# Row transposes of keys, cached keys and values inside the last projection units of a hybrid encoder step

## The chip, the cores and the metric

One core of one Trainium2 chip runs the whole program. The metric is device time in microseconds (us) from start to end of one execution, as a median over several executions. The engines of the core work beside each other and wait for each other through semaphores: TensorE (PE, matrix products and transposes), VectorE (DVE), ScalarE (ACT), GpSimd (POOL) and SyncE (SP, which issues the weight loads). Each engine runs its own instructions strictly in the order in which they are written.

## What is computed

One inference step of a two-layer encoder trunk for 576 rows: 512 rows of a prompt and 64 of a sample, model width 1024, float32. Per layer: a half-step SwiGLU network, a token mixing, a cross-attention into 256 memory tokens, and a second SwiGLU network. The change lies in the token mixing:

```
sb_q, sb_k, sb_v, cv_b, cv_c, cv_h, hg_q, hg_f, hg_i, hg_g = split(h @ w_in)
sb_out = stick_breaking_attention(sb_q, concat(cached k, sb_k), concat(cached v, sb_v))
conv_out = cv_b * causal_short_conv(cv_c * cv_h)
o_hg = rmsnorm(hgrn2_recurrence(hg_q, hg_f, hg_i)) * silu(hg_g)
x = x + rmsnorm(concat(sb_out, conv_out, o_hg) @ w_out)
```

Outputs are, beside the rows themselves, the keys and values `sb_k` and `sb_v` of each row in row order.

## The kernel before

**Layout.** Activations lie feature-major: 128 features on the partitions, 576 rows along them. Every product of full precision is made of three products of split numbers: weights `raw` are loaded by SP, ACT copies them rounded to `w_hi` (line 923), DVE subtracts to get `w_lo` (line 1312), and PE multiplies high by high, low by high, high by low (line 373). One such tile of 128 output features is a *unit* (`unit`, eight k-steps of six matmuls). Three weight buffers go round: the load of unit u is issued when unit u-3 is done. `upcoming(u)` is the split of unit u, a step in ACT's order and one in DVE's. DVE empties each unit from PSUM (line 1614, `proj`, semaphore `tile_e`).

**The projection.** 26 units (m = 0 to 25), in an order that ends with four tiles of queries, four of keys (units 18 to 21) and four of values (units 22 to 25). Work of the recurrence stands between the k-steps of these units: `beside[k]` names what PE does ahead of k-step k. The last of the recurrence's chunks stands in unit 21, `head_squares` in unit 22 (U_NORM), and DVE's head norms in three pieces after units 23 (U_HEAD), 24 and 25. Unit 25 also holds the attention scores of jobs 0 and 1.

**The attention.** The stick-breaking attention is a list of 14 jobs (`SB_JOBS`): per pair of heads, jobs A, B (1024 columns each) and C (512), and two jobs S for the sample's rows (640). For job n PE makes `scores(n)`, ACT makes `keep(n)` and `take(n)` (sigmoids of both signs), DVE makes `weights(n)` (a reversed scan, line 1671, and a product, line 1675), PE turns them (`turn`, line 657), ACT copies them (`turned`), PE multiplies by the values (`attend`, line 682). The buffers of most steps are double, that of `take` is single. `group_hi` and `group_lo` split each finished pair of heads into high and low parts for the output projection.

Ahead of the jobs, when all units are done, PE transposes the values of five blocks of rows (`v_rows`, line 693, four transposes each) and DVE copies them (line 1658). Between the first jobs PE transposes the cached keys (two times four, line 710) and the keys of five blocks (five times four, line 705), `k_out`, with ACT's copies between `turned` and `keep`; the cached keys are needed for the scores of the jobs S, the other ones only for the output.

**POOL's order.** After the recurrence POOL waits for the convolution's input, issues four stores of the convolution's state (pieces of 4 bytes, lines 1835 and 1836), then the loads of cached keys and values, the stores of the recurrence's state, the memsets of the rows `reset_a` and `reset_b` that the scans use, and later the stores of keys and values. The memory tokens (`mtok`, line 1862) are loaded when the attention is done; ACT squares them and takes the root (lines 1187, 1190) ahead of the output projection's first step, and their normed rows are transposed by PE after output units 1 to 4 (line 756).

## Time and profile before

| | us |
|---|---|
| median of 3 runs | 2872.01 |
| lowest and highest run | 2867.66, 2873.49 |
| profiled execution, whole time | 2870.57 |
| profiled execution, span of the trace | 2868.7 |

The profile is of one execution. Times in it are us from the start of the span. Busy time counts instructions, not waits; the matmuls' ends are modelled. The clock is the share of TensorE's full speed that was granted in a stretch. An idle time in square brackets stands ahead of an instruction, with the engine, the tile and the line of what ended it.

### The profile page before, as it was taken

Reading aid. Unit: us, or ns where it says so; the run is one execution under the profiler, and the core shown is the slowest. Engines: PE = TensorE matmul, PEld = TensorE weight load, DVE = VectorE, ACT = ScalarE, POOL = GpSimd, SP = SyncE. Lnnn points to the kernel's source line nnn. Section 1 sums busy time; section 2 is a strip of 40 time slices with the busy share of each in tenths; the row PEclk is TensorE's granted clock in tenths of the full one; section 3 lists DMA queues with packets and bytes.
Section 4 is the critical chain, followed back from the end, with each engine's and each line's share of the span. In section 5 each row is a group of like instructions: output and inputs, shape, how many; then the busy total and the mean of one; then the engine's idle time right before and its main releaser. Section 6 shows DMA issues by size and latency. Waiting matters only on the chain.

```text
span 2868.7 us, 44246 instructions
## 1 busy us (share of the span) xinstructions
PE 2788.5 (97%) x18986; PEld 2593.2 (90%) x18986; DVE 1492.8 (52%) x2041; ACT 1062.4 (37%) x1549; POOL 106.4 (4%) x122
## 2 busy tenths in 40 slices
PE   8999999998999999999999999999989999999997
PEld 7999999996888889999999999999868888999996
DVE  5555326747564465552365552366476446555423
ACT  4333324325453343332343332342164434333322
POOL 0000000001100100000000000000101001000000
PEclk9999999999999999999999999999989999999998
DMA  4222322212333222223222223222223322222321
GB/s 113 80 81 87 89 81 68 67 53 79 99 108 102 61 67 82 86 86 88 76 69 85 80 86 89 75 68 62 81 69 105 89 89 64 84 80 85 90 81 64
DMA packets 420862, 232.97 MB, mean 81 GB/s; under 512 B 7092, under 2 KB 415704, under 8 KB 420728
## 3 DMA queue, kind: packets, MB, share of 16 engines
q1 hardware_dynamic: 414544, 210.33, 25.2%
q0 software_dynamic: 5952, 20.59, 2.2%
q8 instruction: 105, 1.72, 0.2%
q14 instruction: 29, 0.24, 0.0%
q10 hardware_dynamic: 232, 0.08, 0.0%
HBM read 219.44 MB, written 11.54 MB: 81 GB/s over the span
## 4 chain that ended last, share of the span: by engine, by line
PE 87%; DVE 7%; ACT 3%; DMA 1%; issue 1%; ACTq 0%; POOL 0%; DVEq 0%; POOLq 0%
PE PS L385 36%; PE PS L373 19%; PE PS L387 18%; PE PS L360 4%; PE PS L347 2%; PE PS L824 1%; DVE w_lo L1312 1%; DVE y_two L1360 1%; PE PS L543 1%; DVE x L1369 1%; PE PS L851 1%; DMA raw<-in_w_out_dram 1%; DVE h_two L1320 1%; DVE at_w L1671 1%; ACT w_hi L923 1%
## 5 line engine op out<-in xcount | busy, mean ns | idle before, releaser
L385 PE MATMUL PS<-h_two,w_hi 128*128 128x288 f32 (+2 forms) x4032 | 925.3, 338 | 3.0 <-DVE gt L1391 3.0
L1312 DVE TENSOR_TENSOR w_lo<-raw,w_hi 128x1024 fp32r<-128x1024 f32 (+1 forms) x372 | 490.3, 1318 | 677.0 <-ACT w_hi L923 673.0
L923 ACT ACTIVATE w_hi<-raw 128x1024 fp32r<-128x1024 f32 (+1 forms) x372 | 413.6, 1112 | 622.6 <-DMA raw<-in_ffn_down_dram 268.6
L385 PEld LDWEIGHTS PS<-h_two,w_hi 128*128 128x128 f32 x4032 | 604.2, 188 | 3.7 <-issue 3.7
L387 PE MATMUL PS<-h_two,w_lo 128*128 128x288 f32 x2688 | 571.1, 294 | 0.0
L387 PEld LDWEIGHTS PS<-h_two,w_lo 128*128 128x128 f32 x2688 | 474.2, 189 | 58.6
L385 PE MATMUL PS<-a_two,w_hi 128*128 128x288 f32 (+2 forms) x1848 | 423.9, 338 | 0.0
L373 PE MATMUL PS<-h_two,w_hi 128*128 128x288 f32 x2048 | 376.4, 299 | 2.8 <-DVE proj L1614 1.8
L373 PEld LDWEIGHTS PS<-h_two,w_hi 128*128 128x128 f32 x2048 | 304.1, 189 | 8.1 <-issue 3.7
L385 PEld LDWEIGHTS PS<-a_two,w_hi 128*128 128x128 f32 x1848 | 277.0, 188 | 0.0
L387 PE MATMUL PS<-a_two,w_lo 128*128 128x288 f32 x1232 | 261.6, 294 | 0.0
L387 PEld LDWEIGHTS PS<-a_two,w_lo 128*128 128x128 f32 x1232 | 217.3, 189 | 26.9
L373 PE MATMUL PS<-h_two,w_lo 128*128 128x288 f32 x1024 | 218.9, 295 | 0.0
L931 ACT ACTIVATE sq<-PS 128x576 f32<-128x576 f32 x168 | 109.6, 652 | 222.6 <-PE PS L387 222.6
L373 PEld LDWEIGHTS PS<-h_two,w_lo 128*128 128x128 f32 x1024 | 164.7, 188 | 0.0
L1008 ACT ACTIVATE a_two<-ut 128x576 f32 (+1 forms) x88 | 60.4, 686 | 229.2 <-DVE ut L1404 229.2
L1818 POOL TENSOR_TENSOR acc<-acc,sq 128x576 f32<-128x576 f32 x48 | 69.6, 1451 | 1865.5 <-ACT sq L955 1677.4
L360 PE MATMUL PS<-h_two,w_hi 128*128 128x288 f32 x384 | 112.1, 349 | 8.8 <-DVE h_two L1320 5.7
L1001 ACT ACTIVATE sg<-gt 128x576 f32<-128x576 f32 x88 | 60.4, 686 | 144.9 <-DVE gt L1388 138.1
L1407 DVE TENSOR_TENSOR a_two<-ut,a_two 128x576 f32 (+1 forms) x88 | 66.7, 758 | 87.8 <-ACT a_two L1008 87.8
L1341 DVE TENSOR_TENSOR ut<-PS,sq 128x576 f32<-128x576 f32 x84 | 63.6, 757 | 66.5 <-ACT sq L931 66.5
L1614 DVE SCALAR_TENSOR_TENSOR proj<-PS,rinv 128x576 f32<-128x576 f32 x52 | 39.2, 757 | 112.9 <-PE PS L373 112.6
(311 smaller groups left out, 3441.5 us busy)
## 6 DMA issues: line engine op xcount, KB each, us to landing
raw<-in_ffn_gu_dram SPq DMA_DIRECT2D x176, 512.0 KB, 3.8
raw<-in_ffn_down_dram SPq DMA_DIRECT2D x64, 704.0 KB, 4.6
raw<-in_w_in_dram SPq DMA_DIRECT2D x52, 512.0 KB, 3.8
raw<-in_w_out_dram SPq DMA_DIRECT2D x16, 512.0 KB, 4.0
raw<-in_w_mk_dram SPq DMA_DIRECT2D x16, 512.0 KB, 4.0
raw<-in_w_mv_dram SPq DMA_DIRECT2D x16, 512.0 KB, 4.0
raw<-in_w_mq_dram SPq DMA_DIRECT2D x16, 512.0 KB, 4.0
raw<-in_w_mo_dram SPq DMA_DIRECT2D x16, 512.0 KB, 4.0
```

Of the source, the lines that this page charges most:

```text
L360: m = mm(PL[slot][:, h, 0:HT], wt(ws)(a, k), (hi, lo)[b][:, k0 + k, HALF[h]], start=(first and n == 0), stop=(last and n == 2))
L373: m = mm(PL[slot][:, h, 0:HT], wt(ws)(a, k), (hi, lo)[b][:, k0 + k, HALF[h]], start=(first and n == 0), stop=(last and n == 3 * kt - 1))
L385: mm(PW[slot][:, j, 0:c1 - c0], wt(ws)(0, k), row[:, c0:c1], start=begin, stop=end and j == 2, skip_group_check=True)
L387: m = mm(PW[slot][:, j, 0:HT], wt(ws)(1, k), row[:, HALF[j]], start=False, stop=end, skip_group_check=True)
L923: A(whi(c % NW, slice(0, words)), rawu(c % NW, slice(0, words)), ACT.Copy).then_inc(whi_r, 1)
L931: A(to, flat(PS[:, 3 + 3 * slot:5 + 3 * slot, :])[:, HT:HT + T], ACT.Copy).then_inc(part_r, 1)
L1001: A(sg[:, :], gt[:, :], ACT.Silu).then_inc(sg_r, 1)
L1008: A(a_hi[:, at, :], ut[:, :].rearrange("p (o t) -> p o t", o=1), ACT.Copy).then_inc(ahi_r, 1)
L1312: TT(wlo(c % NW, w_), rawu(c % NW, w_), f32(whi(c % NW, w_)), ALU.subtract).then_inc(wlo_r, 1)
L1341: return TT(halves(out), PW[slot][:, 0:2, 0:HT], halves(part), ALU.add)
L1407: TT(a_lo[:, at, :], ut[:, :].rearrange(o1, o=1), f32(a_hi[:, at, :]), ALU.subtract).then_inc(alo_r, 1)
L1818: nc.gpsimd.tensor_tensor(acc[:, :], acc[:, :], sq[:, m % 2, :], ALU.add).then_inc(acc_r, 1)
```

## The change

- Ten groups of four transposes (list `LATE`: cached keys C, blocks of keys K, value tiles V) stand between the k-steps of units 23, 24 and 25, in four PSUM banks, each copied by ACT. The values are now transposed by feature tile (four blocks of rows at once) instead of by block; the fourth tile (the last unit's) and the sample's 64 rows are left for after the units, and ACT copies them.
- `keep(n+2)` stands ahead of `take(n+1)` in ACT's order. The key copies are gone from it.
- `head_squares` stands at k=3 instead of k=6; the Ln/Exp on its result and DVE's head norms stand ahead of the unit they shared an iteration with. The split of output unit 1 is moved from unit 25 to near the end of the attention.
- POOL issues the loads of cached keys and values first, with a semaphore of their own for the keys, then the memset of `reset_a`, then the convolution's stores; the memory tokens are loaded in the middle of the attention, as soon as the tiles that they overwrite are used up, and squared by ACT at job 11. Their root comes from Ln, Exp and a Newton step on DVE instead of a square root and a reciprocal.
- The first output unit waits for the heads' parts pair by pair (at k = 0, 2 and 3) instead of for all at k = 0. The stores of keys are three instead of two.

```diff
+LATE = [("C", 0, U_HEAD, 4, 0), ("C", 1, U_HEAD, 5, 1), ("K", 0, U_HEAD, 6, 2), ("V", 0, U_HEAD, 7, 3),
+        ("K", 1, U_HEAD + 1, 1, 0), ("K", 2, U_HEAD + 1, 3, 1), ("V", 1, U_HEAD + 1, 5, 2), ("K", 3, U_HEAD + 1, 7, 3),
+        ("K", 4, U_HEAD + 2, 1, 0), ("V", 2, U_HEAD + 2, 3, 2)]
+NLATE = len(LATE)
...
@@ -590,11 +596,35 @@
                             m = mm(PX[j][:, h, 0:HT], bones, hE[:, j, h * HT:(h + 1) * HT], start=True, stop=True)
                     m.then_inc(oms_d, 1)
 
+                def late(j):
+
+                    kind, n, _, _, bank = LATE[j]
+                    if j == 0:
+                        pe.wait_ge(hu_r, l + 1)
+                    former = [b for b in range(j) if LATE[b][4] == bank]
+                    if former:
+                        pe.wait_ge(late_e, NLATE * l + former[-1] + 1)
+                    if kind == "C":
+                        pe.wait_ge(kc_l, 16 * (l + 1))
+                    if kind == "V":
+                        pe.wait_ge(tile_e, t + NIN - 4 + n + 1)
+                    for q in range(4):
+                        if kind == "C":
+                            m = nc.tensor.transpose(BK[bank][:, q * P:(q + 1) * P], kpast_tok[:, q % 2, (2 * n + q // 2) * P:(2 * n + q // 2 + 1) * P], ident)
+                        elif kind == "K":
+                            m = nc.tensor.transpose(BK[bank][0:rows(n), q * P:(q + 1) * P], proj[:, K0 + q, n * P:n * P + rows(n)], ident)
+                        else:
+                            m = nc.tensor.transpose(BK[bank][:, q * P:(q + 1) * P], proj[:, V0 + n, q * P:(q + 1) * P], ident)
+                    m.then_inc(late_d, 1)
+
                 def scores(n):
 
                     kind, q = SB_JOBS[n]
                     if n >= 2:
                         pe.wait_ge(take_r, NB * l + n - 1)
+                    else:
+
+                        pe.wait_ge(late_e, NLATE * l + NLATE - 1 + n)
...
                     elif m == U_NORM:
-                        beside[6] = head_squares
-                    elif m == NIN - 1:
-                        pe.wait_ge(hu_r, l + 1)
+                        beside[3] = head_squares
+                    for j, job in enumerate(LATE):
+                        if job[2] == m:
+                            beside[job[3]] = lambda j=j: late(j)
+                    if m == NIN - 1:
                         beside[5] = lambda: scores(0)
                         beside[7] = lambda: scores(1)
                     pe.wait_ge(tile_e, t + m - 1)
...
+                    if n == 0:
+                        pe.wait_ge(vt_e, 2 * (l + 1))
+                        pe.wait_ge(cache_l, 16 * (l + 1))
...
-                def attended():
-
-                    pe.wait_ge(avhi_r, NG * (l + 1))
-                    pe.wait_ge(avlo_r, NG * (l + 1))
+                def attended(q):
+
+                    pe.wait_ge(avhi_r, NG * l + max(3, q + 2))
+                    pe.wait_ge(avlo_r, NG * l + max(3, q + 2))
 
                 for m in range(KD - 1):
                     pe.wait_ge(tile_e, t + m - 1)
 
-                    unit(a + m, m % 2, (a + m) % NW, mix_hi, mix_lo, middle={0: attended} if m == 0 else None,
+                    unit(a + m, m % 2, (a + m) % NW, mix_hi, mix_lo,
+                         middle={q: lambda q=q: attended(q) for q in (0, 2, 3)} if m == 0 else None,
                          order=(4, 5, 6, 7, 0, 1, 2, 3) if m == 0 else None)
...
+                def late(j):
+
+                    kind, n, _, _, bank = LATE[j]
+                    act.wait_ge(late_d, NLATE * l + j + 1)
+                    if kind == "C":
+                        ins = A(kpast[:, 2 * n:2 * n + 2, :], BK[bank].rearrange("p (q t) -> p q t", q=2), ACT.Copy)
+                    elif kind == "K":
+                        to = k_rows[2][0:DEC, :] if n == NCH else k_rows[n // 2][:, n % 2, :]
+                        ins = A(to, BK[bank][0:rows(n), :], ACT.Copy)
+                    else:
+                        ins = A(vtok[:, 0:NCH, n * P:(n + 1) * P], BK[bank].rearrange("p (b f) -> p b f", b=NCH), ACT.Copy)
+                    ins.then_inc(late_e, 1)
+
                 for m in range(NIN):
-                    if m:
+                    if m == U_NORM:
+                        act.wait_ge(oms_d, l + 1)
+                        for j in range(2):
+                            ins = A(halves(hE[:, j, :]), PX[j][:, :, 0:HT], ACT.Ln, scale=1.0 / HD, bias=eps)
+                        link(ins)
+                        A(hE[:, :, :], hE[:, :, :], ACT.Exp, scale=-0.5).then_inc(ors_r, 1)
+                    if m == U_HEAD + 1:
+                        late(4)
+                        late(5)
+                    if 0 < m < NIN - 1:
                         upcoming(a + m + 2)
+                    if m == U_HEAD:
+                        for j in range(4):
+                            late(j)
+                    if m == U_HEAD + 1:
+                        late(6)
+                        late(7)
+                    if m == NIN - 1:
+                        late(8)
+                        late(9)
...
                 keep(0)
                 take(0)
                 keep(1)
+                act.wait_ge(vt_d, 2 * l + 1)
+                A(vtok[:, 0:NCH, 3 * P:4 * P], BK[7].rearrange("p (b f) -> p b f", b=NCH), ACT.Copy).then_inc(vt_e, 1)
+                act.wait_ge(vt_d, 2 * l + 2)
+                A(vtok[0:DEC, NCH, :], BK[6][0:DEC, :], ACT.Copy).then_inc(vt_e, 1)
                 for n in range(NB):
+                    if n + 2 < NB:
+                        keep(n + 2)
                     if n + 1 < NB:
                         take(n + 1)
                     turned(n)
-                    if n < 4:
-                        k_out(2 * n)
-                    if n + 2 < NB:
-                        keep(n + 2)
-                    if n < 3:
-                        k_out(2 * n + 1)
                     if n - 1 in SB_ENDS:
                         group_hi(SB_ENDS.index(n - 1))
                     if n == 3:
@@ -1177,18 +1200,22 @@
                     if n == 4:
                         act.wait_ge(hgo_r, l + 1)
                         A(mix_hi[:, 6:8, :], ot[:, :, :], ACT.Copy).then_inc(hghi, 1)
+                    if n == 11:
+                        act.wait_ge(mem_l, 16 * (l + 1))
+                        for b in range(2):
+                            A(msq[:, b, :], mtok[:, b, :], ACT.Square, accum_out=mss[:, b:b + 1]).then_inc(mss_r, 1)
+                    if n == 12:
+                        upcoming(unit_base(l, "OUT") + 1)
                 group_hi(NG - 1)
 
                 a = unit_base(l, "OUT")
                 pn = 4 * l + 1
+                nc.scalar.preload_act_table_set("natural_log_exp_and_others")
+                act.wait_ge(mss_r, 2 * (l + 1))
+                link(A(mroot, mss, ACT.Ln, scale=1.0 / D, bias=eps))
+                A(mroot, mroot, ACT.Exp, scale=-0.5).then_inc(mrs_r, 1)
+                act.wait_ge(kout_s, 48 * (l + 1))
                 act.wait_ge(mixst_s, 64 * (l + 1))
-                act.wait_ge(mem_l, 16 * (l + 1))
-                for b in range(2):
-                    A(mk_s[:, 4 * b:4 * b + 4, :].rearrange("p k n -> p (k n)"), mtok[:, b, :], ACT.Square,
-                      accum_out=mss[:, b:b + 1]).then_inc(mss_r, 1)
-                act.wait_ge(mss_r, 2 * (l + 1))
-                A(mss, mss, ACT.Sqrt, scale=1.0 / D, bias=eps).then_inc(mrs_r, 1)
-                nc.scalar.preload_act_table_set("natural_log_exp_and_others")
...
+                    if m == U_NORM:
+                        v.wait_ge(ors_r, l + 1)
+                        for j in range(2):
+                            ins = STT(halves(bT[:, j, :]), PX[j][:, :, 0:HT], HD * EPS, halves(hE[:, j, :]), ALU.add, ALU.mult)
+                        ins.then_inc(hu_r, 1)
+                    if 0 <= m - U_HEAD < 3:
+                        head_norm(m - U_HEAD)
                     v.wait_ge(unit_d, a + m + 1)
                     place_ = IN_PLACE[m]
                     STT(halves(proj[:, place_, :]), PL[m % 2][:, :, 0:HT], 0.125 if Q0 <= place_ < Q0 + 4 else 1.0, halves(rinv[:, :]),
                         ALU.mult, ALU.mult).then_inc(tile_e, 1)
-                    if m:
+                    if 0 < m < NIN - 1:
...
+                    if n < 2:
+                        v.wait_ge(reset_r, 2 * l + n + 1)
...
-                for b in range(NXA):
-                    v_rows(b)
-                v.wait_ge(reset_r, l + 1)
                 for n in range(NB):
                     weights(n)
                     if n - 2 in SB_ENDS:
                         group_lo(SB_ENDS.index(n - 2))
-                    if n == 11:
+                    if n == 7:
                         v.wait_ge(cvhi, l + 1)
                         v.wait_ge(mixst_s, 64 * (l + 1))
                         for c in range(2):
                             TT(mix_lo[:, 4 + c, :], proj[:, H0 + c, :], f32(mix_hi[:, 4 + c, :]), ALU.subtract).then_inc(mixlo_r, 1)
                     if n == 6:
                         head_norm(4)
+                upcoming(unit_base(l, "OUT") + 1)
                 group_lo(NG - 1)
...
+                dma(kpast_tok[:, :, :], i["cache_sb_k"][l, 0].rearrange("(b p) h d -> p b (h d)", p=P)).then_inc(kc_l, 16)
+                dma(vpast[:, :, :], i["cache_sb_v"][l, 0].rearrange("(b p) h d -> p b (h d)", p=P)).then_inc(cache_l, 16)
+                dma(o["hg_p"][l, 0].rearrange("(j e) k v -> (e k) j v", j=2), st_p[:, :, :]).then_inc(hst_s, 16)
+                dma(o["hg_s"][l, 0].rearrange("(j e) k v -> (e k) j v", j=2), st_s[:, :, :]).then_inc(hst_s, 16)
+
+                def reset_row(row, ones_at):
+
+                    c0 = 0
+                    for c in (*ones_at, 1024):
+                        ins = nc.gpsimd.memset(row[:, c0:c], 0.0)
+                        if c < 1024:
+                            nc.gpsimd.memset(row[:, c:c + 1], 1.0)
+                        c0 = c + 1
+                    return ins
+
+                reset_row(reset_a, (511,))
                 pool.wait_ge(cu_r, 2 * (l + 1))
                 for c in range(2):
                     with nc.allow_non_contiguous_dma(reason="two rows of the convolution's state, feature-major"):
                         dma(o["conv_p"][l, 0][:, c * P:(c + 1) * P].rearrange("r p -> p r"), proj[:, C0 + c, SEQ - 2:SEQ]).then_inc(mixst_s, 16)
                         dma(o["conv_s"][l, 0][:, c * P:(c + 1) * P].rearrange("r p -> p r"), proj[:, C0 + c, T - 2:T]).then_inc(mixst_s, 16)
-                dma(kpast_tok[:, :, :], i["cache_sb_k"][l, 0].rearrange("(b p) h d -> p b (h d)", p=P)).then_inc(cache_l, 16)
-                dma(vpast[:, :, :], i["cache_sb_v"][l, 0].rearrange("(b p) h d -> p b (h d)", p=P)).then_inc(cache_l, 16)
-                dma(o["hg_p"][l, 0].rearrange("(j e) k v -> (e k) j v", j=2), st_p[:, :, :]).then_inc(hst_s, 16)
-                dma(o["hg_s"][l, 0].rearrange("(j e) k v -> (e k) j v", j=2), st_s[:, :, :]).then_inc(hst_s, 16)
                 pool.wait_ge(unit_d, unit_base(l, "OUT"))
-                for row, ones_at in ((reset_a, (511,)), (reset_b, (383, 511, 895))):
-                    c0 = 0
-                    for c in (*ones_at, 1024):
-                        nc.gpsimd.memset(row[:, c0:c], 0.0)
-                        if c < 1024:
-                            nc.gpsimd.memset(row[:, c:c + 1], 1.0)
-                        c0 = c + 1
                 nc.gpsimd.memset(at_w[0][:, 1024:1025], 0.0)
                 nc.gpsimd.memset(at_w[1][:, 1024:1025], 0.0).then_inc(reset_r, 1)
-                pool.wait_ge(kr2_e, 7 * (l + 1))
-                dma(o["sb_k_p"][l, 0].rearrange("(b p) h d -> p b (h d)", p=P), ktok[:, 0:NCH, :]).then_inc(kout_s, 16)
-                dma(o["sb_k_s"][l, 0].rearrange("p h d -> p (h d)"), ktok[0:DEC, NCH, :]).then_inc(kout_s, 16)
-                pool.wait_ge(vt_e, NXA * (l + 1))
+                reset_row(reset_b, (383, 511, 895)).then_inc(reset_r, 1)
+                pool.wait_ge(mixlo_r, 4 * (l + 1))
+                dma(mtok[:, :, :], i["mem_prompt"][0].rearrange("(b p) d -> p b d", p=P)).then_inc(mem_l, 16)
+                pool.wait_ge(late_e, NLATE * (l + 1))
+                k_out = o["sb_k_p"][l, 0].rearrange("(b p) h d -> p b (h d)", p=P)
+                for b in range(2):
+                    dma(k_out[:, 2 * b:2 * b + 2, :], k_rows[b][:, :, :]).then_inc(kout_s, 16)
+                dma(o["sb_k_s"][l, 0].rearrange("p h d -> p (h d)"), k_rows[2][0:DEC, :]).then_inc(kout_s, 16)
+                pool.wait_ge(vt_e, 2 * (l + 1))
                 dma(o["sb_v_p"][l, 0].rearrange("(b p) h d -> p b (h d)", p=P), vtok[:, 0:NCH, :]).then_inc(y_s, 16)
                 dma(o["sb_v_s"][l, 0].rearrange("p h d -> p (h d)"), vtok[0:DEC, NCH, :]).then_inc(y_s, 16)
 
@@ -1859,7 +1893,6 @@
                 pool.wait_ge(avhi_r, NG * (l + 1))
                 pool.wait_ge(mixlo_r, 4 * (l + 1))
                 pool.wait_ge(y_s, 48 * l + 32)
-                dma(mtok[:, :, :], i["mem_prompt"][0].rearrange("(b p) d -> p b d", p=P)).then_inc(mem_l, 16)
```

## Rows read from the trace of the kernel before

**Rows 1.** The page, busy time, share of the span and instructions by engine.
```profile
PE 2788.5 (97%) x18986; PEld 2593.2 (90%) x18986; DVE 1492.8 (52%) x2041; ACT 1062.4 (37%) x1549; POOL 106.4 (4%) x122
```

**Rows 2.** Stretches: start:end, length, busy per engine, granted clock, DMA share, GB/s.
```profile
674.37:728.04 53.67, 44.06 (x418) 31.80 (x418) 44.58 (x37) 37.75 (x53) 2.65 (x4) 0.90 0.14 45
2085.74:2136.85 51.11, 42.66 (x408) 30.98 (x410) 44.67 (x37) 37.02 (x53) 2.62 (x4) 0.90 0.14 47
650.00:656.00 6.00, 6.00 (x47) 6.00 (x46) 5.59 (x8) 0.00 (x0) 2.93 (x5) 1.00 0.12 22
...
668.60:688.00 19.40, 14.29 (x76) 10.89 (x76) 14.61 (x14) 9.85 (x13) 0.00 (x0) 0.65 0.02 7
...
720.00:730.00 10.00, 5.70 (x68) 4.69 (x68) 7.97 (x8) 5.25 (x7) 0.00 (x0) 1.00 0.00 1
...
2134.45:2141.35 6.90, 6.90 (x52) 5.74 (x52) 2.37 (x3) 2.20 (x3) 0.00 (x0) 0.56 0.01 2
```

**Rows 3.** Timeline of PE, layer 0: start, length, engine, line, operation, [idle before].
```profile
665.43 0.43 PE L373 MATMUL PS<-h_two,w_hi 128*128 128x288 f32 x2
...
669.11 4.07 PE L693 MATMUL PS<-cst,proj 128*128 128x128 f32 x20 [3.25 <-DVE proj L1614]
...
677.95 1.97 PE L657 MATMUL PS<-cst,at_w 128*128 128x128 f32 x8 [2.49 <-DVE at_w L1675]
...
725.64 1.09 PE L657 MATMUL PS<-cst,at_w 128*128 128x128 f32 x8 [3.12 <-DVE at_w L1675]
...
730.14 0.54 PE L373 MATMUL PS<-mix_hi,w_hi 128*128 128x288 f32 x2
...
743.09 0.66 PE L756 MATMUL PS<-cst,mtok 128*128 128x128 f32 x4
745.48 0.50 PE L373 MATMUL PS<-mix_hi,w_hi 128*128 128x288 f32 x2 [1.73 <-DVE w_lo L1312]
```

**Rows 4.** The same of layer 1: projection's end, first and third output unit.
```profile
2076.28 0.43 PE L373 MATMUL PS<-h_two,w_hi 128*128 128x288 f32 x2
...
2141.35 0.54 PE L373 MATMUL PS<-mix_hi,w_hi 128*128 128x288 f32 x2
...
2156.56 0.51 PE L373 MATMUL PS<-mix_hi,w_hi 128*128 128x288 f32 x2 [1.71 <-DVE w_lo L1312]
```

**Rows 5.** Chain that ended last (start, length, what), and DVE's timeline in units 21, 22.
```profile
650.33 12.74 DMA raw<-in_w_out_dram
...
634.36 0.29 DVE L1565 TENSOR_TENSOR ot<-ot,PS 128x128 f32<-128x128 f32 x1
...
643.95 0.76 DVE L1614 SCALAR_TENSOR_TENSOR proj<-PS,rinv 128x576 f32<-128x576 f32 x1 [6.44 <-PE PS L373]
```

**Rows 6.** Timelines of ACT and DVE at the first jobs of layer 0.
```profile
670.19 1.02 ACT L1116 ACTIVATE at_k<-PS 128x1024 f32<-128x1024 f32 x1
...
680.87 0.59 ACT L1146 ACTIVATE kpast<-PS 128x512 f32<-128x512 f32 x1
...
689.14 2.29 DVE L1671 TENSOR_TENSOR_SCAN at_w<-at_k,reset_a 128x1024 f32<-128x1024 f32 x1 [4.59 <-ACT at_k L1116]
```

**Rows 7.** PE where four transposes stand between two k-steps of another unit.
```profile
837.45 0.42 PE L373 MATMUL PS<-h_two,w_hi 128*128 128x288 f32 x2
837.71 0.60 PE L810 MATMUL PS<-cst,mtok 128*128 128x128 f32 x4
838.06 0.51 PE L373 MATMUL PS<-h_two,w_hi 128*128 128x288 f32 x2
838.41 0.42 PE L373 MATMUL PS<-h_two,w_lo 128*128 128x288 f32 x2
```

**Rows 8.** DMA issues: out<-in, queue, count, KB each, median us to landing.
```profile
raw<-in_w_in_dram SPq DMA_DIRECT2D x52, 512.0 KB, 3.8
...
mtok<-in_mem_prompt_dram POOLq DMA_DIRECT2D x2, 1024.0 KB, 5.3
...
kpast_tok<-in_cache_sb_k_dram POOLq DMA_DIRECT2D x2, 512.0 KB, 12.4
```

More of the change, by code:

```diff
@@ L714, in _ @@
[L714 to L718 removed]
+                pe.wait_ge(tile_e, t + NIN)
+                for b in range(NCH):
+                    m = nc.tensor.transpose(BK[7][:, b * P:(b + 1) * P], proj[:, V0 + 3, b * P:(b + 1) * P], ident)
+                m.then_inc(vt_d, 1)
+                for q in range(4):
+                    m = nc.tensor.transpose(BK[6][0:DEC, q * P:(q + 1) * P], proj[:, V0 + q, SEQ:T], ident)
```

77 lines of the change are left out of this document (13 added, 64 removed).

## The prediction

> **What bounds the kernel now.** I read the page first [rows 1]: TensorE (PE) is busy 97% of the span, so nearly everything that shortens the kernel must either take PE work away or close a hole in PE's stream. Then the stretches [rows 2]: the change lives in one place per layer, from the end of the input projection (665.86 in layer 0, 2076.71 in layer 1, the ends of the last projection matmuls in [rows 3, 4]) to the output projection. In the loop there PE is not the bound: from the first scan to the end of the last weights, VectorE (DVE) works 44.58 of 53.67 us in layer 0 and 44.67 of 51.11 in layer 1 [rows 2], the same work twice, with 9.1 and 6.4 us of stalls. Third, PE in order of time [rows 3]: after the projection it idles 3.25 us for DVE's last `proj` tile, does 20 value transposes, and reaches the first `turn` only at 677.95, 12.1 us after the projection; its output projection starts at 730.14, and there its third unit (745.48) waits 1.73 us for weights that were split late. Fourth, who made DVE late: the chain [rows 5] holds 12.74 us of the load of the first output unit, since DVE's split of it stands ahead of the head norms and of the last tile. Last, the clock [rows 2]: 0.65 on the mean between 668.6 and 688, after that idle time, and 1.00 from 720 to 730; in the tail of layer 1 0.56. Those are full (2.4 GHz) and half speed (1.2) mixed.
>
> **The change part by part.** I call E the end of the last projection unit, E' the same end afterwards, w(n) the end of DVE's weights of job n.
>
> *Transposes into the units.* Ten groups of four 128x128 transposes now stand inside units 23 to 25. What one costs there is shown by a like insertion [rows 7]: the four start at 837.71, the next matmul at 838.06 (0.35), and that matmul pair takes 0.35 to its next where 0.27 is usual (837.45 to 837.71 is 0.26). So 0.44 each, 4.4 us a layer. Bounds: 0.35 from the first part alone; 0.60 if nothing of the four overlaps with what follows (their listed time, [rows 7]); 0.8 at the half clock, which is 4.07 us over five groups of four [rows 3]. I take 0.44, the row with the same surroundings and clock. E' = E + 4.4.
>
> *What hides the copies.* ACT makes ten copies of 0.59 us [rows 6] in these units, where it mostly waits for loads, and the PSUM banks are used again only after two or three other insertions. The head norms and the Ln/Exp move ahead of the unit they shared; `head_squares` goes from k=6 to k=3, three k-steps of 0.8 us sooner, and what follows is due a unit later. I cost these at nothing; without that cover it would be DVE's 2.9 us of head norm.
>
> *POOL's queue.* The loads of cached keys and values now go ahead of the four convolution stores instead of behind them and no longer wait for the convolution. The last chunk's output is added by 634.7, unit 23 starts at 643.9 [rows 5], and the first insertion is due four k-steps of 0.8 later, 647.1; so 12.4 us are there, just the time that the load needs now with the stores ahead of it [rows 8]; a load of twice the size takes 5.3 [rows 8]. I take no wait; the bound is the 12.4, again about zero. Behind the stores stand only memsets of DVE's reset rows, 0.1 us of which fall after E'.
>
> *Late loads.* From 650 to 656 the DMA engines carry 22 GB/s [rows 2], while the convolution stores are out, and the load of output unit 0 takes 12.74 [rows 5] instead of 3.8 [rows 8]. The stores stay at the same moment. The load starts 1.8 us later (unit 24's start is 643.9 + 6.45 + 4x0.44 = 652.1) and no longer shares the engines with 1.1 MB of cache loads, so I estimate its landing at 9 us after its start, about 661: the engines come free of the stores near 657, and 3.8 us of load follow. This now matters in a new place: ACT's split of that unit stands ahead of the copies of insertions 6 and 7, and PE's insertion 9 (k=3 of unit 25, due at 652.1 + 11.0) waits for copy 6. Landing plus split 1.06 plus copy 0.59 must be under 11.0: landing under 9.3. I take 0; the upper bound, with 12.74, is a PE wait of 3.4.
>
> *Start of the loop.* DVE's last tile is no longer behind split or head norm, ACT has its table loaded before E', so `keep(0)` runs at once: 1.02 us [rows 6], scan(0) from E' + 1.15. The five value copies (3.1 us of DVE) are gone; PE has 8 transposes left, inside that wait. w(0) = E' + 4.7 instead of E + 12.0.
>
> *The loop.* DVE's work stays 44.6, in jobs of 3.45 us (1024 columns), 1.85 (512) and 2.3 (sample). Its old stalls stood mostly where `keep` came late: 4.59 us ahead of the scan at 689.14 [rows 6], when PE ran at half clock and ACT had the key copies between. Those go. New is ACT's order, `keep(n+2)` ahead of `take(n+1)`: after a short job DVE finishes its next scan while `take` is still queued behind a `keep` that waits for PE. Walking the queues with the durations above I get waits for `take` at jobs 3 (1.35 us), 6 (1.05), 11 (0.7) and 13 (0.4, the memory tokens' squares stand ahead of it): 3.5 us. w(13) = 1.15 + 44.6 + 3.5 = E' + 49.2. Bounds: no stall, or the old 9.1. Then turn, copy and attend of the last job take 2.1 now (728.04 to 730.14) and some 2.8 then, since a split of 1.06 stands between two copies. The output unit starts at E' + 52.0.
>
> *The output projection.* The pairwise wait is worth nothing: even now PE reaches k=0 four k-steps after the start, when the last low part is done. But unit 1's weights, the memory load and its squares now come early, and the square root's two table loads (2.6 us) shrink to one. So the third unit starts 12.95 (two units, 730.14 to 743.09) plus 0.35 after the first: E' + 65.3. Now it is E + 79.62 and E + 79.85 [rows 3, 4].
>
> *Sum.* Layer 0: 65.3 + 4.4 - 79.62 = -9.9. Layer 1: -10.15. Together -20 against the profiled execution's 2870.57 (span 2868.7), so 2850.5. The median of the runs, 2872.01, lies 1.4 above that execution: I say 2852.
>
> *A rule that speaks against it.* The clock stands at 1.00 in 720 to 730 with PE busy only 57% [rows 2]. The Trainium skill, TensorE: Matmul & The Clock Gate, section "A second HAM failure mode: psum-queue depth-cycling", says that short idle times between groups of matmuls can by themselves make the clock swing between half and full. By this rule taking transposes out of the loop, which leaves it emptier, could cost clock; the row speaks against it for the steady loop, and the price is that of the first rival.
>
> **The rivals.**
> (a) *Half clock at the start of the loop.* PE still waits some 1.0, 1.7 and 1.2 us within the first 8 us. For: it ran at half speed here, after idle times of 3.25 [rows 3]. Against: an idle time of 3.12 in the middle (725.64, [rows 3]) left it at full speed; in layer 1's tail, also after 3.1, it fell (0.56 [rows 2]). Price: turn, scores and attend each twice as long for three jobs, of which 0.9 + 1.5 + 0.3 = 2.7 us reach DVE. 2857.
> (b) *The new wait inside unit 25.* If the output load needs 12.4 us or more after its issue, PE stands for 3.1 or longer at insertion 9, and the clock falls inside a projection unit: 3.4 of waiting, five k-steps of 0.8 at half speed (+4.0), the scores of jobs 0 and 1 (+2.9), and the slow start (+2.7) make 13.0 against the 10.0 gained: +3.0 a layer, 2878, slower. For: 12.74 is what this load takes now. Against: its companions are gone. Between 9.3 and 12.4 it costs only the wait, up to 3.1 a layer (2858).
> (c) *The stalls stay.* If the loop keeps 9.1 and 6.4 us of stalls under the new ACT order and the insertions cost 0.8 each, layer 0 ends at 1.15 + 44.6 + 9.1 + 2.8 - 64.3 + 8.1 - 2.0 = -0.5 and layer 1 at -3.6: 2868, no difference. Against: the stalls have named causes that go.
>
> **How the numbers follow.** Forecast 0.70 (2846 to 2858, short waits in unit 25 among it), (a) 0.16, (b) with the clock falling 0.06, (c) 0.08. The range goes from no loop stalls and insertions of 0.35 (-8.8) to 2865: (a) and a 3.1 us wait together (+11.6) and some more for insertions of 0.60. A measurement here tells apart about 0.2%, 5.7 us: faster is the forecast and (a), 0.86; same is (c), 0.08; slower is (b), 0.06.
>
> **What would show it.** In the profile after: E' 4.4 us later than E; PE's stretch from E' to the first output matmul 52 us (64.3 before); first `turn` 4.8 us after E'; DVE busy 44.6 in a loop of some 48; no idle time ahead of the third output unit; clock 1.00 after E'. Wrong would be a PE wait for an ACT copy in units 23 to 25, a clock under 0.9 in the loop, or DVE waits for `take` above 6 us a layer.

## The result and the profile after

| | before | after |
|---|---|---|
| median of 6 runs each, us | 2870.74 (2867.53 to 2873.49) | 2856.52 (2851.68 to 2859.60) |
| ratio, 95% interval | | 0.9947 (0.9937 to 0.9957) |
| profiled execution, us (span) | 2870.57 (2868.7) | 2856.87 (2854.0) |

By the ratio the change takes 15.2 us off; the forecast was 2852, some 20 off, with a range of 2843 to 2865. So the sign and the place were right, and about a quarter of the forecast gain is missing. The page's row of the engines, which answers [rows 1], shows only 5 us less TensorE time: the change closed holes.

```profile
PE 2783.2 (98%) x18986; PEld 2587.9 (91%) x18986; DVE 1487.0 (52%) x2035; ACT 1064.2 (37%) x1559; POOL 106.8 (4%) x124
```

The marks of [rows 3] and [rows 4] in the timeline of TensorE (PE) after, layer 0 and then layer 1 (start, length, engine, line, operation, idle time before and who ended it):

```profile
646.54 0.60 PE L613 MATMUL PS<-cst,kpast_tok 128*128 128x128 f32 x4
646.89 0.51 PE L379 MATMUL PS<-h_two,w_hi 128*128 128x288 f32 x2
...
662.71 0.66 PE L617 MATMUL PS<-cst,proj 128*128 128x128 f32 x4 [0.20 <-ACT vtok L1074]
...
669.68 0.43 PE L379 MATMUL PS<-h_two,w_hi 128*128 128x288 f32 x2
...
674.87 1.60 PE L689 MATMUL PS<-cst,at_w 128*128 128x128 f32 x8 [1.81 <-DVE at_w L1699]
...
703.76 1.97 PE L689 MATMUL PS<-cst,at_w 128*128 128x128 f32 x8 [2.33 <-DVE at_w L1699]
707.73 2.08 PE L645 MATMUL PS<-proj 64*128 64x512 f32 x4
...
727.38 0.53 PE L379 MATMUL PS<-mix_hi,w_hi 128*128 128x288 f32 x2
...
740.27 0.60 PE L762 MATMUL PS<-cst,mtok 128*128 128x128 f32 x4
740.63 0.51 PE L379 MATMUL PS<-mix_hi,w_hi 128*128 128x288 f32 x2
...
2066.22 0.66 PE L617 MATMUL PS<-cst,proj 128*128 128x128 f32 x4 [0.31 <-ACT vtok L1074]
...
2127.31 0.53 PE L379 MATMUL PS<-mix_hi,w_hi 128*128 128x288 f32 x2
...
2140.55 0.51 PE L379 MATMUL PS<-mix_hi,w_hi 128*128 128x288 f32 x2
```

The input projection's last unit ends at 670.11 (E'). The first turn stands 4.76 us behind it, the output projection 57.27, its third unit 70.52, with no idle time ahead of that. In layer 1 the ends are 2073.62, and 53.69 and 66.93 behind it. The output projection was forecast at 52.0 and the third unit at 65.3. So layer 0 lacks 5.3 us and layer 1 lacks 1.7 us, and the lines at 703.76 and 707.73 say where: an idle time of 2.33 us, then the scores of a 1024-column job in 2.08 us. The stretches (length, busy per engine, granted clock, DMA share, GB/s), as in [rows 2]:

```profile
670.10:727.40 57.30, 47.38 (x428) 33.38 (x427) 46.18 (x38) 41.64 (x57) 5.26 (x15) 0.85 0.21 70
703.00:714.00 11.00, 10.24 (x66) 7.23 (x68) 7.90 (x7) 5.09 (x7) 1.58 (x3) 0.55 0.80 301
2073.60:2127.30 53.70, 43.32 (x427) 30.38 (x426) 46.03 (x38) 41.41 (x57) 5.24 (x15) 0.94 0.22 75
```

From 703 to 714 the granted clock is 0.55, nearly all half speed (1.2 GHz). VectorE (DVE) does the same work in both layers, and no more than before: 46.18 and 46.03, of which 1.23 is the split that now falls into the stretch. Its timeline in layer 0 shows what the slow matmuls cost it:

```profile
698.82 1.42 DVE L1721 TENSOR_TENSOR mix_lo<-proj,mix_hi 128x576 fp32r<-128x576 f32 x2
...
711.78 0.69 DVE L1699 TENSOR_TENSOR at_w<-at_w,at_t 128x512 f32<-128x512 f32 x1 [1.97 <-ACT at_t L1154]
...
716.84 1.23 DVE L1699 TENSOR_TENSOR at_w<-at_w,at_t 128x1024 f32<-128x1024 f32 x1 [2.17 <-ACT at_t L1154]
```

Its waits for `take` (releaser L1154) sum to 7.30 us in layer 0 and 5.89 in layer 1, where 3.5 was forecast.

### The profile page after: what moved, and what is told of

Read it like the earlier page. It is cut to its first block, busy times and chain, and to the rows that moved or that the text cites. A ratio compares the mean times of both kernels' runs of the same rounds, so it can differ in the third digit from the quotient of the medians.

```text
span 2854.0 us, 44258 instructions
## 1 busy us (share of the span) xinstructions
PE 2783.2 (98%) x18986; PEld 2587.9 (91%) x18986; DVE 1487.0 (52%) x2035; ACT 1064.2 (37%) x1559; POOL 106.8 (4%) x124
## 4 chain that ended last, share of the span: by engine, by line
PE 89%; DVE 6%; ACT 3%; DMA 1%; issue 1%; ACTq 0%; POOL 0%; DVEq 0%; POOLq 0%
PE PS L391 36%; PE PS L379 20%; PE PS L393 18%; PE PS L366 4%; PE PS L353 2%; PE PS L830 1%; DVE y_two L1387 1%; PE PS L549 1%; DVE x L1396 1%; PE PS L857 1%; DVE w_lo L1339 1%; DVE h_two L1347 1%; ACT w_hi L929 1%; DMA raw<-in_w_out_dram 1%; PE PS L645 1%
```

## The experiments

Ratios are to the kernel before, run beside each version on the same chip. In the tables E' is the end of the last projection unit in the profiled execution, which is one of several, and the two numbers in a cell are layers 0 and 1.

**What takes the 5 us.** Three theories. T1: DVE's two conv subtractions (L1721, 1.42 us), now after job 7 and so behind the short sample jobs, leave TensorE a hole ahead of turn 8, and the clock falls to half for some 10 us. T2: the burst of transfers, 301 GB/s in that same stretch, holds the loop up. T3: ScalarE's (ACT) new order, `keep` ahead of `take`, makes the waits.

The subtractions after job 5:

```
-                    if n == 7:
+                    if n == 5:
                         v.wait_ge(cvhi, l + 1)
```

> The changed kernel with DVE's two low parts of the convolution (1.42 us) after job 5 instead of after job 7. Theory 1 (TensorE's clock): PE's idle time ahead of the turn of job 8, 2.33 us now, falls to about 1.0, the granted clock stays at 1.00 through jobs 8 to 13 (0.55 now in layer 0), and the 1.42 us fill a wait for take that stands there anyway; 5 to 8 us less than the changed kernel, ratio to the kernel before about 0.992. Theory 2 (the 3 MB of loads and stores that POOL issues right after these parts slow the loop): they only come 2.4 us earlier, 0 to 2 us less, 0.994 to 0.995. Theory 3 (ACT's order, keep ahead of take, is what costs): the waits for take at jobs 10 and 11 stay near 2 us each, 0 to 2 us less.

Changed kernel with 20 transposes whose results nobody reads, on TensorE ahead of turn 8:

```
+                    if n == 8:
+                        for _ in range(20):
+                            nc.tensor.transpose(BK[7][:, 0:P], cst[:, 3, :], ident)
                     turn(n)
```

> The changed kernel with 20 transposes of a constant into an unused PSUM bank on PE ahead of the turn of job 8 (about 1.8 us of work that nobody reads, in 2.33 us of idle time). Theory 1: with that hole filled the clock stays at 1.00 in jobs 8 to 11, the waits for take at jobs 10 and 11 shrink below 1 us; layer 0 some 4 us shorter, layer 1 some 2, ratio about 0.993. Theories 2 and 3: PE was not the bound, no change or up to 1 us longer, 0.9945 to 0.995.

The stores of keys and values ahead of the load of the memory tokens on GpSimd's queue:

```
-                pool.wait_ge(mixlo_r, 4 * (l + 1))
-                dma(mtok[:, :, :], i["mem_prompt"][0].rearrange("(b p) d -> p b d", p=P)).then_inc(mem_l, 16)
                 pool.wait_ge(late_e, NLATE * (l + 1))
...
+                pool.wait_ge(mixlo_r, 4 * (l + 1))
+                dma(mtok[:, :, :], i["mem_prompt"][0].rearrange("(b p) d -> p b d", p=P)).then_inc(mem_l, 16)
```

> The changed kernel with POOL's stores of keys and values issued ahead of the wait for the low parts, so 2 MB move about 25 us earlier and only the 1 MB load of the memory tokens is left at job 8. Theory 1: the clock falls after the idle time of 2.33 us as before, time unchanged within 2 us, 0.994 to 0.9955. Theory 2: without the burst the clock stays up and jobs 8 to 11 run without long waits, 4 to 6 us less, about 0.993. Theory 3: unchanged.

`take`, `turned`, `keep`, the order of before:

```
-                    if n + 2 < NB:
-                        keep(n + 2)
                     if n + 1 < NB:
                         take(n + 1)
                     turned(n)
+                    if n + 2 < NB:
+                        keep(n + 2)
```

> The changed kernel with ACT's order of the kernel before: take(n+1), turned(n), then keep(n+2). Theory 3: the waits of DVE for take (about 1 us each at jobs 2, 3 and 6, 2 at jobs 10 and 11) go, some 5 us a layer, 0.991. Theory 1: waits for keep take their place (0.5 to 1.0 each, as the kernel before shows them at the jobs behind a short one), 2 us a layer; about 1 us a layer gained, unless the idle time at job 8 changes and the clock with it; 0.993 to 0.9955.

| | ratio (95%) | output projection at E' + | clock, 32 to 40 us behind E' |
|---|---|---|---|
| after | 0.9947 (0.9937 to 0.9957) | 57.27, 53.69 | 0.53, 0.79 |
| subtractions after job 5 | 0.9934 (0.9917 to 0.9951) | 55.05, 51.78 | 0.57, 1.00 |
| fillers | 0.9931 (0.9917 to 0.9944) | 51.97, 52.35 | 1.00, 1.00 |
| stores first | 0.9944 (0.9931 to 0.9956) | 56.75, 56.43 | 0.57, 0.55 |
| `take` first | 0.9951 (0.9939 to 0.9963) | 56.19, 56.07 | 0.57, 0.55 |

T3 falls: with the old order DVE's waits for `take` shrink to 0.87 and 0.88 us, but its waits for `keep` grow from 0.35 to 5.78 and 5.66. The output projection comes 1.1 us earlier in layer 0 and 2.4 later in layer 1, and the clock falls as deep. T2 falls too: with the stores ahead the loop is as late, at 131 and 125 GB/s in the 8 us of the table's last column where the change as made has 334 and 335. And with the fillers the transfers are the same (77 GB/s over the loop, after 70) while nothing is late. The stretch of the whole loop with fillers, layer 0:

```profile
672.15:724.00 51.85, 42.60 (x447) 30.98 (x446) 45.91 (x38) 41.61 (x57) 5.27 (x15) 1.00 0.23 77
```

And TensorE's timeline in it, at the fillers:

```profile
703.02 2.35 PE L735 MATMUL PS<-cst 128*128 128x128 f32 x20
705.51 1.09 PE L689 MATMUL PS<-cst,at_w 128*128 128x128 f32 x8
707.82 1.13 PE L645 MATMUL PS<-proj 64*128 64x512 f32 x4
```

The fillers take the place of the idle time, the turn behind them 1.09 in place of 1.97, the scores 1.13 in place of 2.08, and the loop ends at the 52 us of the forecast. This is not peculiar to the profiled execution: the mean granted clock of a whole execution is 0.994 to 0.996 in all six with the fillers, 0.991 to 0.994 in the six of the change as made, and 0.990 to 0.992 in the eleven of the next two rows of the table, which ran on the same chip as the fillers. By the ratios, more work on the engine takes 4.6 us off the kernel, but the two intervals still overlap. T1 holds in its main point, the clock, but not in its detail: with the subtractions earlier, the idle time ahead of turn 8 was only 1.05 us in layer 0 and the clock fell there all the same. TensorE's timeline of that kernel, then its stretch:

```profile
703.13 1.80 PE L689 MATMUL PS<-cst,at_w 128*128 128x128 f32 x8 [1.05 <-DVE at_w L1699]
```

The granted clock is the third number from the end:

```profile
703.00:713.00 10.00, 9.87 (x75) 6.85 (x76) 7.07 (x7) 4.87 (x6) 0.00 (x0) 0.66 0.55 225
```

In layer 1 of the same execution the idle time was 1.05 us as well, and the clock stood at 1.00. The length of this one idle time does not settle it, and what does stays open.

**With the clock held.** Both edits together, to see whether they add; and more work for DVE with the fillers in place, to see whether it is what binds then:

```
+                        for _ in range(2):
+                            link(TT(mix_lo[:, 4, :], proj[:, H0, :], f32(mix_hi[:, 4, :]), ALU.subtract))
                         for c in range(2):
                             TT(mix_lo[:, 4 + c, :], proj[:, H0 + c, :], f32(mix_hi[:, 4 + c, :]), ALU.subtract).then_inc(mixlo_r, 1)
```

> Changed kernel with both edits that gained: the low parts of the convolution's output after job 5 and not 7, and 20 filler transposes ahead of the turn of job 8. Theory (with the clock held VectorE's work sets the loop, and moving one piece of it changes nothing): output projection 51.5 to 52.5 us after the end of the head's unit in both layers, 2851 to 2852.5 us as with the fillers alone. Rival (the idle time and the clock are two losses that add): 2848 to 2850.

> Changed kernel with the fillers ahead of the turn of job 8, and the low part of one convolution tile written three times over instead of once on VectorE in the loop (2 x 0.71 us more work and two waits for itself). Theory (with the clock held the loop is bound by VectorE's queue): the output projection starts 1.4 to 1.8 us later than with the fillers alone in each layer, 3 to 3.6 us in all, 2855.5 us. Rival (TensorE or ScalarE binds, VectorE has slack): no difference, 2852.

| | ratio (95%) | median, us | output projection at E' + | third unit at E' + |
|---|---|---|---|---|
| both edits | 0.9929 (0.9917 to 0.9942) | 2852.05 | 52.49, 52.57 | 65.74, 65.82 |
| DVE twice more | 0.9944 (0.9931 to 0.9957) | 2855.00 | 54.67, 53.55 | 67.91, 66.79 |

The edits do not add: 2852, as with either alone. Layer 0 with both, in the stretch that was at half speed:

```profile
703.00:715.00 12.00, 11.81 (x132) 9.02 (x130) 10.25 (x8) 8.08 (x12) 0.45 (x1) 1.00 0.64 244
```

244 GB/s at a clock of 1.00: the transfers alone bring no clock down. The 1.42 us of DVE work added per layer moved the output projection by 2.7 and 1.2 us, 3.9 in all, and the ratio by 0.0013, or 3.7 us (3 to 3.6 expected). That is what a loop bound by DVE gives, and not the rival's no difference. It is not clean, though: the intervals of the two ratios overlap, and in layer 0 the granted clock over the loop was 0.94 with the added work and 1.00 without, so some of the 2.7 may be the clock. By the ratios each of the three versions without added work (subtractions after job 5, fillers, both) lies 4 to 5 us below the change as made, but their intervals overlap with its own, and among the three no difference can be told.

**What the parts of the change are worth.** The order of the queues alone, on the kernel before (the core of the edit; ACT has the same):

```
+                    if 0 <= m - U_HEAD < 3:
+                        head_norm(m - U_HEAD)
                     v.wait_ge(unit_d, a + m + 1)
...
-                    if m:
+                    if 0 < m < NIN - 1:
                         upcoming(a + m + 2)
...
+                upcoming(unit_base(l, "OUT") + 1)
                 group_lo(NG - 1)
```

> Kernel before with only the change of order in the queues: head norms and the scaling of the head ahead of the unit's wait on VectorE and ScalarE, head squares at row tile 3, the split of the second output unit put after the loop; all row transposes stay in the attention. Theory (the two parts of the change pay separately): the idle time ahead of the first turn shrinks from 12.1 to some 7.5 us after the end of the head's unit, since the first scores' matmuls no longer wait for the late scaling, and the split no longer holds the start of the output projection; the transposes go on costing what they did. That is 4 to 6 us a layer, ratio 0.996 to 0.997. Rival (nearly all of the gain comes from the order of the queues and the moving of transposes gives back what it takes): 13 to 15 us, ratio about 0.995.

The same with 20 fillers ahead of turn 8:

> The kernel with the order change alone, and 20 filler transposes on TensorE ahead of the turn of job 8. In the order change alone VectorE ran 3.6 us ahead of before in layer 1 up to job 9 (41.3 against 44.9 us) and 0.7 us ahead from job 11 on, with matmuls of the scores of 2.08 us there in place of 1.13. Clock theory: the fillers keep the 3 us, the output projection starts at 60.5 to 61.5 us after the end of the head's unit, some 5 to 6 us more are gained over the two layers: ratio 0.995 to 0.9965. Rival (something else, ScalarE's copies or the matmuls of the attention, takes the lead back): the ratio stays 0.9975.

That again, with the convolution's four stores after the cache loads on GpSimd's queue, as in the change:

> The kernel with the order change and the fillers at job 8, and the changed kernel's order on GpSimd's queue: the four 1 KB stores of the convolution's state after the loads of the cached keys and values and the two state stores, not ahead of them. With the order change alone the first turn stood behind the copy of the first scores on ScalarE, and that behind the split of the w_out load, which landed 1.5 to 2.6 us before the end of the head's unit. Theory (the late landing holds the first turn): the load lands 4 us or more earlier, the first turn comes 7 to 8 us after the end of the unit and not 9 to 11.5, the output projection at 58 to 59.5 us: ratio 0.994 to 0.9955. Rival (the stores only move their collision to the next load, and the landing stays late): ratio 0.9975, first turn as before.

And the kernel before with only fillers ahead of turn 0, with fillers ahead of turns 0 and 8, and with only the stores after the cache loads:

> Kernel before with 20 transposes of the identity, results unused, on TensorE ahead of the first turn of each layer's attention, where it was idle for 2.5 us. In before the granted clock is 0.79, 0.65, 0.71 in the first 24 us of the loop in layer 0 and 0.65, 0.50 in the first 16 of layer 1. Clock theory (a stretch in which TensorE does little lets the clock fall, and the fillers hold it): the clock is 0.9 or more from the second 8 us on, and the output projection starts 2 to 5 us earlier in a layer, ratio 0.997 to 0.9985. Rival (the start of the loop is set by VectorE and ScalarE and their copies, at either clock): the time is the same or up to 3 us longer, by the fillers' own time.

> Kernel before with the fillers ahead of both the first turn and the turn of job 8. Clock theory: VectorE is ahead of before by 1 us to job 9 in layer 0 already with the first fillers and lost it at jobs 10 and 11; with both the output projection starts at 61 to 63 us in both layers, ratio 0.997 to 0.998. It also gives what the clock alone is worth in the kernel before, against which the two parts of the change can be priced with the clock held. Rival (the loop of before has no slack that the clock could give back): 0.998 as with the first fillers alone.

> Kernel before with the stores of the convolution's state after the loads and state stores on GpSimd's queue, nothing else. Theory of the landing: ScalarE takes the w_out load 4 us or more earlier, VectorE's late scaling follows it, and the first turn comes 8 to 10 us after the end of the head's unit in place of 12: 4 to 8 us in all if the clock in the middle of the loop holds, ratio 0.997 to 0.9985. Rival (VectorE's own late work, head norm and two splits, sets the first turn at either landing): ratio 0.999 to 1.

| | ratio (95%) | first turn | output projection |
|---|---|---|---|
| before | 1 | E + 12.09, 12.62 | E + 64.28, 64.64 |
| order | 0.9975 (0.9963 to 0.9987) | 9.10, 8.99 | 63.68, 64.08 |
| order, fillers | 0.9978 (0.9965 to 0.9990) | 10.85, 11.56 | 62.46, 62.25 |
| order, fillers, stores | 0.9973 (0.9962 to 0.9984) | 8.61, 8.96 | 61.61, 62.07 |
| fillers at 0 | 0.9981 (0.9969 to 0.9992) | 12.37, 13.16 | 63.99, 64.38 |
| fillers at 0 and 8 | 0.9984 (0.9972 to 0.9996) | 14.77, 13.20 | 65.79, 63.92 |
| stores | 0.9990 (0.9979 to 1.0000) | 11.80, 11.06 | 69.58, 68.18 |

The order alone is worth 7 us of 15 by its ratio. That is less than either theory gave it, though the interval reaches into the first theory's 0.996 to 0.997. The first turn comes 3.0 and 3.6 us earlier, the output projection only 0.6. But the profiled execution was the longest of its twelve, 2870.61 us, so its marks show none of the 7 us. The twelve differ with their mean granted clock: two took 2856.6 and 2856.9 at 0.993, no longer than the median of the whole change, and the other ten 2862.9 to 2870.6 at 0.987 to 0.990. So what the order is worth depends on the clock that the execution gets. The timeline of TensorE of the order alone shows in layer 1 where the lead goes:

```profile
2117.63 2.08 PE L615 MATMUL PS<-proj 64*128 64x512 f32 x4
...
2122.40 1.14 PE L615 MATMUL PS<-proj 64*128 64x384 f32 x8
```

The stretch around these lines:

```profile
2114.70:2122.70 8.00, 8.00 (x61) 5.36 (x61) 4.82 (x5) 3.80 (x7) 0.00 (x0) 0.61 0.01 2
```

It is the same place, behind the sample jobs, at half speed, here with 2 GB/s of transfers. With the fillers the loop keeps the lead (first turn to output projection 51.6 and 50.7 us, against 54.6 and 55.1 with the order alone), but the median is no better, and my expectation (0.995 to 0.9965) failed. In that profiled execution the first turn came later by 1.8 and 2.6 us. ACT's timeline at the first output unit's weights in layer 0, with the order alone:

```profile
663.66 1.06 ACT L923 ACTIVATE w_hi<-raw 128x1024 fp32r<-128x1024 f32 x1 [14.71 <-DMA raw<-in_w_out_dram]
```

The same row with the fillers:

```profile
665.36 1.06 ACT L927 ACTIVATE w_hi<-raw 128x1024 fp32r<-128x1024 f32 x1 [15.44 <-DMA raw<-in_w_out_dram]
```

That split stands ahead of the copy of the first scores, 2.56 and 1.47 us before the unit's end (666.22 and 666.83). The granted clocks say a little more. The profiled execution with the fillers has a mean of 0.992, the other eleven 0.988 to 0.991, so its loop shows the clock at its best. Over all executions the clock lies 0.0021 above that of the kernel before beside it, against 0.0009 with the order alone; with the fillers in the changed kernel it is 0.0071. So here the fillers held the clock only in part. Why, and how far landings differ in the executions that were not profiled, stays open. With the stores moved as well, ACT still waits 13.84 us for the load, and the first turn stays at 8.6 to 9.0: my expectation of 7 to 8 failed. TensorE's timeline there shows what is left:

```profile
664.63 2.41 PE L693 MATMUL PS<-cst,proj 128*128 128x128 f32 x20 [1.26 <-DVE proj L1627]
...
671.98 1.97 PE L657 MATMUL PS<-cst,at_w 128*128 128x128 f32 x8 [2.49 <-DVE at_w L1681]
```

DVE's, between these two:

```profile
665.40 3.08 DVE L1664 COPY vtok<-PS 128x512 f32<-128x512 f32 x5 [0.82 <-PE PS L693]
668.39 2.27 DVE L1677 TENSOR_TENSOR_SCAN at_w<-at_k,reset_a 128x1024 f32<-128x1024 f32 x1
```

The value transposes and their 3.08 us of copies now are the chain. So by these rows it takes the rest of the change to go from 8.6 to 4.75; no run moves the value transposes alone. Against the kernel with both edits, per layer: first turn 4 us earlier (8.6 and 9.0 to 4.75), the loop 5.3 shorter (53.0 and 53.1 to 47.7 and 47.8), the third unit 2 closer to the first (15.36 and 15.17 to 13.25), and 4.4 and 5.2 longer units: 13 us in two layers. The two ratios are 12.6 us apart. How much of the 13 is the clock that the loop gets, 0.92 here and 0.97 with both edits, is not separated.

The runs on the kernel before tell less. With fillers at turn 0 the median gains 5 us. The clock did rise in the profiled execution, to 1.00 and 0.79 in the second 8 us of the loop where before it was 0.65 and 0.50. But the marks in the table move by 0.3 us only, as the rival said, so the gain isn't shown to come from there; the two executions differ by 2.6 us before the fillers of layer 0 start (E at 663.28 against 665.86). The profiled execution may not be typical: its mean clock is 0.990, the low end of its ten (0.990 to 0.994, and 0.986 to 0.991 for the kernel before beside it). With fillers in both places the result is the same, 0.9984, and my expectation of 61 to 63 failed: the first turn came late, with TensorE idle for 4.59 us behind the projection in layer 0. The stores alone give nothing that can be told from no change. The profile is of the longest of its twelve executions (2876.35 us, a clock of 0.78 and 0.80 from E to the output projection where before has 0.89 and 0.84), so its late output projections are not typical.

## Why the prediction was right, and where its sum was off

**Transposes into the units: right.** The next matmul comes 0.35 us after an insertion (646.54 to 646.89), as in [rows 7]. From the end of unit 22 the three units take 26.57 us where they took 21.91: +4.66, of which 0.20 is the wait at 662.71; 4.4 was said. Layer 1: +4.8 with a wait of 0.31. Both waits are for an ACT copy in unit 25, one of the forecast's three signs of being wrong, in a small size.

**Late loads and rival (b): right, and nearer than the forecast made it seem.** ACT's row of the split, after:

```profile
661.11 1.06 ACT L929 ACTIVATE w_hi<-raw 128x1024 fp32r<-128x1024 f32 x1 [5.62 <-DMA raw<-in_w_out_dram]
```

It starts 9.5 us after the load's issue at 651.64 (9 was estimated), and PE waits 0.20. In the kernel with the fillers the same load took 10.4 us in layer 0 and 11.66 in layer 1 (issued at 2051.66), again ACT's timeline:

```profile
2063.32 1.06 ACT L932 ACTIVATE w_hi<-raw 128x1024 fp32r<-128x1024 f32 x1 [7.80 <-DMA raw<-in_w_out_dram]
```

And TensorE's at insertion 9:

```profile
2064.91 0.66 PE L617 MATMUL PS<-cst,proj 128*128 128x128 f32 x4 [2.38 <-ACT vtok L1077]
```

The wait is the landing less 9.3, the deciding value of the forecast: 11.66 gives 2.38, 9.5 gives 0.20, and in the kernel with the stores first 11.2 gave 1.94. Where it reached 1.94 and 2.38, the way from insertion 9 to E' grew as well, from 7.40 us to 8.95 and 8.92, at a granted clock of 0.81, while waits up to 1.2 left it at 7.4 and 1.00: the half clock inside the unit that (b) feared, at a smaller size. With the wait itself it cost 3.5 and 3.9 us of these layers, not 13, since no landing reached 12.4. But here (b) was too mild: it let landings from 9.3 to 12.4 cost only the wait.

**Start of the loop: right.** First turn at E' + 4.76; 4.8 was said.

**The loop: the step that was mis-sized.** DVE's work was right (44.6 forecast; 46.18 and 46.03 less the split's 1.23 make 44.95 and 44.80). But from the first scan to the end of the last weights the loop still takes 52.86 and 50.26 us, where 48 was said and before had 53.67 and 51.11 [rows 2]: the waits for `keep` went (6.66 and 4.82 before, 0.35 after), and waits for `take` of about the same size came. So the change as made gains only 0.8 us a layer in the loop; the rest of its gain is the earlier start (first scan 1.15 us behind E', 8.51 and 9.03 behind E before) and the third output unit, less the longer units. With the fillers the loop takes 48.54 and 48.91, as said.

The waits for `take` were given 3.5 us by walking the queues at full clock. With the clock held they are 4.14 and 4.55 (fillers) and 4.01 and 3.51 (both edits); after as made they are 7.30 and 5.89. So the walk was about right and its silent condition was not: it took matmuls at 1.00 throughout and left out that the subtractions moved from job 11 to job 7 (a line of the diff that neither the list of the change nor the prediction names) open a hole ahead of turn 8. The other two signs of being wrong came in layer 0: waits for `take` of 7.30, over the 6 named, and a clock of 0.85 over the loop, under the 0.9; layer 1 kept within both (5.89 and 0.94). Rival (a) had the mechanism, half clock, and its size about right (2.7 us a layer, against 5.3 and 1.7), but at the start of the loop, where the clock is 0.82 over the first 8 us and then 0.96, and the first turn was not late. Its price, 2857, lies within the forecast's 2846 to 2858, as does the measured time, so the time alone would not have told the two apart: that it fell there is in part luck.

Against a swinging clock I had set one row at 1.00 with PE busy 57% in [rows 2]. The row spoke of one stretch of one loop; behind the sample jobs the emptier loop did swing, 0.55 from 703 to 714. The Trainium skill, TensorE: Matmul & The Clock Gate, section "A second HAM failure mode: psum-queue depth-cycling", says that short idle times between groups of matmuls can by themselves make the clock swing. The trace after agrees: an idle time of 2.33 us stands ahead of the turn at 703.76.

**The output projection: right.** The wait of 1.73 us ahead of its third unit [rows 3] is gone; the third unit stands 13.25 behind the first, 13.3 said.

**The sum.** With both edits the units cost +4.4 and +5.2, and the third unit stands at 65.74 and 65.82 where it stood at 79.62 and 79.85 [rows 3, 4]: -9.5 and -8.8, 18.3 us, against the 20 of the forecast; the span is 18.0 shorter, and the ratio gives 20.4. For the change as made the same sum is -4.4 and -8.1. What lies between is mostly layer 0, with its half speed from 703 to 714 and the waits behind it.

**Rival (c)** came by half. In size the loop kept DVE's stalls, 8.7 and 6.2 us (the loop less DVE's work in it) where (c) has 9.1 and 6.4, though for `take` at half clock and not for the causes named there, which went. Its other half, insertions of 0.8, did not come: they cost 0.47 and 0.48, waits included. Its 2868 priced both.

## What to carry to other kernels

Cost a loop of small matmuls at both clocks before trusting a walk of its queues: where another engine binds it, taking work off TensorE opens holes, and half speed in one place can turn into waits of the engine that binds. Where such a hole follows a run of short jobs, some filler matmuls that nobody reads are a cheap test and sometimes the cure: here they held the clock in the changed kernel, but gained nothing that can be told with the order alone. Compare the profiled execution's time and clock with those of the other executions before reading its marks as the kernel's. When a copy stands behind a weight split on an in-order queue, work out the landing from which it is late, and compare that with the spread of landings and not with one.

## What the runs showed of the hardware that I had not expected

- Twenty idle transposes, 2.35 us of TensorE time in a hole of 2.33, kept the granted clock at 1.00 where it was 0.55, and the loop of layer 0 ended 5.3 us sooner.
- An idle time of 1.05 us at the same place was followed by a clock of 0.66 over 10 us in one layer and by 1.00 in the other layer of the same execution, so one idle time read from a trace doesn't tell whether the clock will fall.
- Executions of one kernel differ in their clock, and in time with it: with the order alone, 2856.6 us at a mean clock of 0.993 and 2870.6 at 0.987, in one set of twelve.
- The same 512 KB load, issued at the same point of the program, took 9.1 to 11.7 us in the fourteen layers of the seven profiled executions of the changed kernel and its versions, which in a layer differ only behind it.
